# Moving the gate's multiplication by R from GpSimd to VectorE, and the second half's eviction further back, in a four-layer SwiGLU stack

## What was changed

It does three things. The multiplication of the gate by R leaves GpSimd's queue and stands in the up job's `s_sum` on VectorE, between the addition and the multiplication by y, which waits for it. The sum S4 (`combine`, part 1) is placed behind the split of S1 S2 instead of behind that of A11 A12. And the second half's `s_sum` is placed one matmul step further back.

```diff
                 if jb == 4 and i >= 5:
                     h = i - 5
-                    later = [("s_sum", job, h, (P, Q)[h])]
+                    if h == 0:
+                        later = [("s_sum", job, h, P)]
+                    else:
+                        soon.append((1, ("s_sum", job, h, Q)))
                     soon += [(1 + 2 * h, ("s_act", job, h)), (3 + 2 * h, ("s_low", job, h))]
...
-        if first and e[0] == "split_low":
-            out.append(("combine", u, 1))
+        if u is not None and plan.units[u].kind == "S1 S2" and e[0] == "split_low":
+            out.append(("combine", u - 1, 1))
...
             gate = gate_key(job, h)
-            e.wait_ge(*S.gated.at(gate))
+            e.wait_ge(*S.act_turn.at(gate))
+            e.tt(w, w, m["R"][:, :], ALU.mult).then_inc(*S.evict.up())
+            e.wait_ge(*S.evict.now())
             e.tt(y, y, w, ALU.mult).then_inc(*S.evict.up(("y",) + key))
...
-    def s_act(job, h):
-        if job.post == "ffn_gate":
-            key, w = (job.name, job.c0, h), m["scr"][:, h, :]
-            e.wait_ge(*S.act_turn.at(key))
-            e.tt(w, w, R, ALU.mult).then_inc(*S.gated.up(key))
```

More of the change, by code:

```diff
@@ L2624, in stick_mask @@
             t.then_inc(*S.diagonal.up((name, l, h, b)))
-    todo = dict(load_mem=load_mem, load_x=load_x, evict=evict, diff_values=diff_values, stick_mask=stick_mask, s_act=s_act)
+    todo = dict(load_mem=load_mem, load_x=load_x, evict=evict, diff_values=diff_values, stick_mask=stick_mask)
     for name, *args in K.order:
```

## What the kernel has to compute

```python
def _swiglu(x, w_in, w_out):
    gu = x @ w_in
    return (jax.nn.silu(gu[..., :D_FF]) * gu[..., D_FF:]) @ w_out
...
x = x + _swiglu(_rmsnorm(x, g_ffn[i]), w_ffn_in[i], w_ffn_out[i])
```

## Baseline

| | before |
| --- | --- |
| median of 3 runs | 3516.12 us (3514.73 to 3516.15) |
| the profiled execution's own time | 3516.2 us |
| its span | 3514.5 us |
| mean granted TensorE clock | 0.999 of full speed |
| TensorE matmul busy | 3477.9 us (99%) |
| TensorE weight loads busy | 2972.9 us (85%) |
| VectorE busy | 2323.3 us (66%) |
| ScalarE busy | 1503.2 us (43%) |
| GpSimd busy | 352.6 us (10%) |

### Its profile

The page is one execution under the profiler, slowest core; times in us unless marked ns, Lnnn a source line. Parts: engine busy times, 40 slices in busy tenths (PEclk is TensorE's granted clock), DMA queues, the critical chain, the costliest instruction groups (busy, mean ns, idle before and its releaser), DMA issues.

```text
span 3514.5 us, 57187 instructions
## 1 busy us (share of the span) xinstructions
PE 3477.9 (99%) x24350; PEld 2972.9 (85%) x24350; DVE 2323.3 (66%) x3170; ACT 1503.2 (43%) x2367; POOL 352.6 (10%) x323
## 2 busy tenths in 40 slices
PE   9999999999999999999999999999999999999998
PEld 8887999877799987889987888998887777888887
DVE  5446788645688865478874558888667777655444
ACT  5435444444444443344444444445433333633222
POOL 2012111100111111111110211013000000010000
PEclk9999999999999999999999999999999999999999
DMA  7212233321333332323332223333422222543232
GB/s 235 74 58 93 93 100 103 107 65 57 97 97 97 102 114 78 103 91 96 109 102 79 66 78 96 107 95 101 124 62 80 83 60 71 189 122 100 91 100 74
DMA packets 325344, 338.07 MB, mean 96 GB/s; under 512 B 12000, under 2 KB 306146, under 8 KB 324834
## 3 DMA queue, kind: packets, MB, share of 16 engines
q1 hardware_dynamic: 324802, 334.33, 30.6%
q10 hardware_dynamic: 288, 0.09, 0.0%
HBM read 319.69 MB, written 14.68 MB: 95 GB/s over the span
## 4 chain that ended last, share of the span: by engine, by line
PE 93%; DVE 4%; ACT 1%; issue 1%; POOL 1%; ACTq 0%; DVEq 0%; POOLq 0%
PE P L105 91%; PE P L108 2%; DVE lo L126 1%; DVE sP L156 0%; DVE sA L126 0%; DVE rw_S L126 0%; DVE scr L126 0%; POOL acc L126 0%; POOL sP L169 0%; ACTq L173 0%; DVE x L126 0%; DVE ds L134 0%; DVE rw_S L134 0%; DVE rw_k L134 0%; ACT hi L119 0%
## 5 line engine op out<-in xcount | busy, mean ns | idle before, releaser
L105 PE MATMUL P<-aH,lo 128*128 128x512 f32 (+1 forms) x2552 | 928.0, 364 | 3.1 <-DVE q L134 1.4
L105 PE MATMUL P<-aH,hi 128*128 128x512 f32 (+1 forms) x2552 | 904.0, 354 | 0.0
L105 PE MATMUL P<-aL,hi 128*128 128x512 f32 (+1 forms) x2552 | 902.5, 354 | 0.0
L119 ACT ACTIVATE hi<-raw 128x1024 fp32r<-128x1024 f32 (+2 forms) x599 | 583.5, 976 | 603.9 <-PE P L105 600.5
L126 DVE TENSOR_TENSOR lo<-raw,hi 128x1024 fp32r<-128x1024 f32 (+2 forms) x599 | 696.4, 1176 | 134.9 <-ACT hi L119 134.8
L105 PEld LDWEIGHTS P<-aH,lo 128*128 128x128 f32 x2552 | 482.1, 189 | 88.3 <-issue 16.1
L105 PEld LDWEIGHTS P<-aL,hi 128*128 128x128 f32 x2552 | 481.7, 189 | 68.6 <-issue 5.3
L105 PEld LDWEIGHTS P<-aH,hi 128*128 128x128 f32 x2552 | 481.2, 189 | 68.0
L105 PE MATMUL P<-tH,lo 128*128 128x256 f32 x1152 | 327.0, 284 | 2.8 <-DVE lo L126 2.8
L105 PE MATMUL P<-bH,lo 128*128 128x512 f32 x832 | 326.6, 393 | 0.0
L105 PE MATMUL P<-tH,hi 128*128 128x256 f32 x1152 | 325.1, 282 | 0.0
(11 more groups left out here) (340 smaller groups left out, 5539.1 us busy)
## 6 DMA issues: line engine op xcount, KB each, us to landing
raw<-in_w_ffn_in_dram SPq DMA_DIRECT2D x176, 512.0 KB, 3.7
raw<-in_w_in_dram SPq DMA_DIRECT2D x163, 512.0 KB, 3.9
raw_side<-in_w_ffn_out_dram SPq DMA_DIRECT2D x64, 512.0 KB, 3.5
raw<-in_w_ffn_dram SPq DMA_DIRECT2D x62, 512.0 KB, 3.7
raw<-in_w_o_dram SPq DMA_DIRECT2D x26, 512.0 KB, 3.6
raw<-in_w_ffn_out_dram SPq DMA_DIRECT2D x32, 384.0 KB, 3.3
raw<-in_w_mem_kv_dram SPq DMA_DIRECT2D x16, 512.0 KB, 6.2
held_dram<-hold SPq DMA_DIRECT2D x24, 256.0 KB, 2.7
```

The source lines that it names most:

```text
L105: return self.e.matmul(out, l, r, start=start, stop=stop, skip_group_check=skip) if self.e else Nothing()
L119: return self.e.activation(out, in_, func, scale=scale)
```

## A guess before measuring

TensorE was taken to bound the kernel, VectorE mattering only where its writes come too late. Terms 3.8 - 2.4 + 5.7 = 7.1 us, against 3516.2 us, gave 3523.3 us; range 3517.5 to 3529.0 us.

## Measured

Run time stayed within half a per cent, up by 0.22%.

| | before | after |
| --- | --- | --- |
| median | 3515.42 us of 14 runs (3513.85 to 3517.64) | 3522.86 us of 14 runs (3520.97 to 3525.08) |
| ratio, 95% interval | | 1.0022 (1.0015 to 1.0028) |
| the profiled execution's own time | 3516.2 us | 3522.4 us |
| its span | 3514.5 us | 3520.6 us |
| mean granted clock | 0.999 | 0.999 |

A forecast was written before the change was run, and what follows sets the result against it.

The forecast's parts named there:

- VectorE's queue, eleven steps: Up job to next gate job: VectorE's operations laid out from first eviction at 394.79 to split of A22 at 403.57.
- the rival's 3518.6 us: Rival in which VectorE steps behind an own result take 0.61 us: no third-product loss, +2.4 us in all; chance 0.08.
- The third product, 32 x 0.12: Gate jobs after down work: third product's weight load 0.12 us late in each of 32, 3.8 us.
- two paths that agree: Gate's third product: snapshot gives a load at 404.39, A22 one at 404.31 or a little later; 0.13 us late.
- The pair, 4 x 0.6: Gate job directly followed by its up job, once per layer: 0.6 us saved each, 2.4 us.
- The layer's end, 4 x 1.43: Last up job of each layer: last bL and its weight load 1.43 us later, no slack, 5.7 us.
- Slower by more: Rival: third product waits 0.30 us in each of 32 gates, two waits served in turn; 3529.1 us, chance 0.17.
- bound of 0.30 us: Upper bound on the third product's delay per gate, if a wait on two semaphores costs more, as at 602.10.
- Faster: Rival: all 1.20 us per layer regained at the adjacent jobs and last bL in time; 3511.4 us, chance 0.03.
- gains nothing by itself: Claim that taking R from GpSimd gains nothing, since nothing TensorE needs waits for it.
- The costs put at nothing: GpSimd's stretching of S4 at gate jobs' first evictions, and weight slots freed 1.25 us later after up jobs: no cost.

The follow-up runs named there:

- r_only: Kernel before with R moved to VectorE, but S4 and the second eviction left in their old places; 14.1 us slower than before, ratio 1.0040.
- no_r: Kernel before with GpSimd's multiplication by R left out of the 72 seven-product up halves; -1.8 us against before, ratio 0.9995.
- order_only: Changed kernel with R put back on GpSimd, both moves in VectorE's queue kept; 2.5 us slower than the kernel before, ratio 1.0007.
- r_one_pair: order_only with R on VectorE only in the up job directly behind its gate job, once per layer; -1.8 us against the kernel before, ratio 0.9995.
- silu_late: Changed kernel with up jobs' R's early; at the pair, ScalarE's snapshot precedes the S3 S4 split and the second Silu is later; -5.3 us against before, 0.9985.
- r_early_last: Changed kernel with both R's of each layer's last up job put ahead of the split of its down weights; +1.5 us against before, ratio 1.0006.
- double_r: Changed kernel with each multiplication by R in an up job done twice; +63.6 us against the kernel before, ratio 1.0182.

## Looking back

### Why the prediction was right

It said 3523.3 us, within 0.5 us of the median. The steps below show that the mechanism was right; that the total is so close is in part luck. The three terms measure 4.2, -2.2 and 5.8 us, each a little on the slow side of its forecast (3.8, -2.4, 5.7), 7.8 us in all against 7.1; the hundredths at other loads, which the prediction didn't count, take 0.75 us off again. By its own steps:

- *VectorE's queue, eleven steps.* From the first eviction to the split of A22 it laid out 8.78 us (394.79 to 403.57), and to the snapshot 9.19 us (to 403.98). Timelines of the changed kernel, VectorE and then ScalarE:

```profile
394.62 0.69 DVE L126 TENSOR_TENSOR scr<-kept,P 128x512 f32<-128x512 f32 x1 [0.50 <-PE P L105]
395.34 0.69 DVE L126 TENSOR_TENSOR scr<-scr,R 128x512 f32<-128x512 f32 x1
396.07 0.69 DVE L126 TENSOR_TENSOR scr<-scr 128x512 f32<-128x512 f32 x1
...
403.40 0.69 DVE L126 TENSOR_TENSOR lo<-raw,hi 128x512 fp32r<-128x512 f32 x1
...
646.69 0.68 DVE L126 TENSOR_TENSOR bL<-scr,bH 128x512 fp32r<-128x512 f32 x1
...
403.81 0.36 ACT L119 ACTIVATE kept<-P 128x256 f32<-128x256 f32 x1
```

  394.62 to 403.40 is 8.78 us and to 403.81 is 9.19 us, both to the hundredth. The steps between agree to 0.02 us, so no errors cancel in the sum. The price of a step behind an own result, 0.72 us, stands in the rows (395.34 to 396.07 is 0.73), and the rival's 3518.6 us, which took 0.61, falls. What the Trainium skill ("VectorE: DVE Perf Modes", section "The DRAIN you can't avoid") says of a semaphore behind each operation, that it costs nothing extra, it measured on a chain of `tensor_copy`; it doesn't carry over to these rows.
- *The third product, 32 x 0.12.* It measured 0.13 us. The snapshot comes last, ending at 404.17, with the load at 404.22; A22 ends at 404.09. The prediction's "two paths that agree" weren't quite that in its own numbers: 404.31 for A22 is 0.05 us late, and 0.12 us only with the restart of its row at 602.10. That the delay isn't carried on is seen in the number of gates that pay it, 32 of 32, always by the same amount.
- *The pair, 4 x 0.6.* 0.54 us: the fourth product lost 0.09 us, as allowed for, and the third's snapshot came as laid out.
- *The layer's end, 4 x 1.43.* 1.45 us; bL ends at 647.37, the load comes at 647.43. No slack, as its rows had said.
- *"Slower by more", 0.30 us a gate.* Not in the changed kernel. r_only measures 0.30 us, but mostly for another reason than the rival's. There A22 comes last, ending at 404.28, with the snapshot long done (403.35), and the load follows A22 by 0.11 us, as at 602.10 before. So the dearer restart exists: 0.11 to 0.12 us in all 36 late third products of r_only, against 0.05 us behind the snapshot in all 36 of the changed kernel. Why they differ stays open. It makes only 0.06 of the 0.30 us; the other 0.24 is A22 itself, which ends 0.19 us later than in the changed kernel. There the dearer restart behind A22 would give a load at 404.21, no later than the snapshot's 404.22. The prediction's bound of 0.30 us had no working: the row that it names gives 0.12. That r_only came to the same figure is luck.
- *"Faster".* Its second condition failed, bL in time. Its first, that the 1.20 us at the pair could all be had, is true but for 0.04 us; yet taking GpSimd out of VectorE's way wasn't enough, it took two moves on ScalarE as well.

One sentence was wrong: that taking R from GpSimd "gains nothing by itself". In the old order it gains 1.5 us (no_r), and in the new order R on GpSimd at the pair would have cost some 4 us more than R on VectorE there (order_only against r_one_pair). The sum was right because it laid out the pair with an undisturbed S4. The costs put at nothing cost nothing that shows, since no load outside the three places moved by more than 0.08 us.

### What to carry to other kernels

Price an operation that is moved to another engine by the queue it joins: list that queue step by step up to each point where the bounding engine waits, and see what is last there. The same 72 operations cost 14 us, 7 us or nothing here, by their place. Where a reorder sets a two-input VectorE operation beside a GpSimd one, count its wait too; and a loss that is mended at one wait may only move to the next, so look at the gap behind it.

### What the runs showed of the hardware

GpSimd's R held up the VectorE operations with two inputs in SBUF that started while it ran. In the kernel before and in order_only all of them of 128x512 ended 0.55 us after R did (0.64 us where they started in R's last 0.05 us), all of 128x1024 1.08 us after it. Additions with one input from PSUM, such as `x<-x,P`, kept their 0.68 us beside R. All 72 of S4 in order_only (least, median and longest in ns):

```profile
L126 DVE TENSOR_TENSOR raw<-raw,sums x72: 677/681/1781, 364.0 to 2409.6; 128x512 f32<-128x512 f32 x72
```

S4's median was 1142 ns before and is 681 ns where S4 stands behind the split of S1 S2, though GpSimd does as much as before: the move alone took S4 out of GpSimd's way in most jobs, and into it at the pairs. The hold itself didn't go away. It fell on 36 splits of S1 S2 (1.71 to 2.32 us in place of 1.22) and 32 of A22 (1.48 us in place of 0.69), where TensorE didn't need them yet, and so cost time at the four pairs alone.

The column of the four layers has outliers that come from TensorE's clock. The kernel before has one stretch at a lower clock in its four layers, and silu_late (like no_r and r_early_last) has none. Busy time by stretch with the granted clock behind it, first the kernel before, then silu_late:

```profile
872.00:876.50 4.50, 4.44 (x13) 3.54 (x14) 4.32 (x11) 2.98 (x9) 0.00 (x0) 0.62 0.05 11
```

```profile
870.00:875.00 5.00, 4.38 (x20) 3.50 (x20) 4.83 (x12) 3.54 (x9) 0.00 (x0) 1.00 0.03 5
```

In the one the granted clock is 0.62 on average, so part of it was spent at the lower of the two levels (1.2 GHz); in the other it is 1.00 throughout, and the same loads follow each other faster, which adds up to 1.56 us. Ahead of it TensorE had waited twice for VectorE, 1.01 and 0.61 us, but in silu_late it waited as long there (1.00 and 0.62 us) and its clock stayed up, so these waits alone don't decide it. The changed kernel has the stretch too. In double_r it is missing at that place, but three others have come, each within 1.5 us behind a layer's end, where the gap between two loads is now 3.24 us (the first of the four ends has the same gap and no such stretch). In the first of the three the granted clock is 0.57 from 1287.5 to 1291.5 us. Each of them adds 1.6 us. Why the clock falls in one execution and not in another stays open; a single profiled execution of this kernel can differ by as much, and the medians are what to compare.
